# Two issuing queues instead of one for the experts' weight pieces of a two-block transformer kernel

## The chip, the core and the metric

The kernel runs on one core of a Trainium2 chip. The time is device microseconds of one execution; the comparison is between the kernel before and the kernel with one change, by the median of several runs. "Span" is the time from the first to the last instruction in a profiled execution.

## The reference, cut to what matters

Two blocks are computed for 256 tokens of width 1024 in float32. The first mixes tokens in four branches and ends in a dense feed-forward layer; the second has attention, and ends in a mixture of 16 experts of hidden width 512. Only the experts matter here:

```
def hier_moe(h, w_rg, b_rg, w_re, b_re, w1, w3, w2):
    ...
    gates = jnp.einsum('tk,tke->et', w_top, one_hot(eid, N_EXPERTS))
    def expert_step(acc, xs):
        w1e, w3e, w2e, ge = xs            # gate, up, down weights of one expert
        y = (jax.nn.silu(t @ w1e) * (t @ w3e)) @ w2e
        return acc + ge[:, None] * y, None
    acc, _ = lax.scan(expert_step, jnp.zeros_like(t), (w1, w3, w2, gates))
```

Each token goes to two experts of one group. The weights of one expert are 1024x512 (gate), 1024x512 (up) and 512x1024 (down), 2 MB each, and all 16 experts are read whole: 96 MB.

## The kernel before

All weights stream from HBM in pieces of 1 MB (128 partitions x 2048 values). Up to the experts a ring of four places (`ring`) holds them; SyncE asks for the pieces in order, and ScalarE, VectorE and GpSimd split most of them into two parts (`w_hi`, `w_lo`, line 427) for the products. GpSimd also computes the inverse roots of the norms (line 587) and issues a few loads of its own (line 580), among them the 1 MB of `ctx`.

For the experts, places grow to 13 (`LATE_RING`): nine (`late_ring`) lie over `w_hi`, `w_lo` and `acts`, which are free once the product with `w_out_2` ("out2") is done, and four are those of `ring`, free when the last modulation pieces ("mod_g2") are used. `plan_late` lists the 96 pieces in the order in which TensorE uses them: expert e's gate, up, gate, up (first halves of the contraction, then second halves), then the two down pieces of expert e-1. Piece f goes to place f % 13.

SyncE walks that list (lines 546 to 556). Before the first piece it waits for out2; before pieces 9 to 12, for the last use of the ring's place; from piece 13 on, for `late_used`, which TensorE raises by one for every piece it has used, in the same order: piece f waits for f - 12 pieces used. Each transfer raises a semaphore of its place by 16 when it lands (`late_landed`), and TensorE waits for that before it uses the piece (`late_wait`).

TensorE takes the experts one after another. For each: gate and up products (lines 1118 and 1119), tokens gathered for a later group (line 1102), the hidden rows of the expert before turned (line 1135), a part of the sum over experts (line 1159), and the down product of the expert before (line 1149). After expert 15's gate and up products its own hidden rows, down product and sum follow, then the last norm and the stores. Expert weights are not split: each is one product in float32. An extra path for crowded experts exists; it is entered only when an expert has more tokens than its window, and the trace does not show it.

In GpSimd's list, the loads of constants, the splitting of out2's pieces and the two roots of the norm ahead of the experts ("x4") come last, followed only by the two roots of the last norm.

Of the kernel before, what the change touches and what calls it, by code (L numbers as in the profile page):

```python
# [48 lines left out]
RING = 4  # L49
LATE_RING = 13  # L50
# [159 lines left out]
def block_pair_kernel(nc, a, out):  # L210
    chunks = plan_chunks(a)
    pieces, units, units_of = plan_units(chunks)
# [8 lines left out]
    with ctx:  # L221
# [5 lines left out]
        def sem(name):  # L227
            if name not in sems:
                sems[name] = ctx.enter_context(nc.semaphore(name))
            return sems[name]  # L230
# [154 lines left out]
        def late_raw(f):  # L385

            slot = f % LATE_RING
            buf, slot = (late, slot) if slot < LATE_RING - RING else (ring, slot - (LATE_RING - RING))
            v = buf[:, slot * SLOT:(slot + 1) * SLOT]
            k = 2 if late_order[f][0] == "down" else 4  # L390
            return v.rearrange("p (k n) -> p k n", k=k)

        late_landed = [sem(f"late_landed{slot}") for slot in range(LATE_RING)]

        def late_wait(eng, f):
            eng.wait_ge(late_landed[f % LATE_RING], 16 * (f // LATE_RING + 1))

        late_used = sem("late_used")

# [120 lines left out]
        def whole_chunk(half, k=KT):  # L520
            v = ring[:, half * KT * COL:(half + 1) * KT * COL]
            return v.rearrange("p (k n) -> p k n", k=k)

        @block.sync
        def _(sp):
            for n, (first, count) in ROWS.items():
                v = a[n]
                if n == "w_conv":
                    v = v[0].rearrange("k (j p) -> (k j) p", p=P)
                elif len(v.shape) == 1:  # L530
                    v = v.rearrange("(j p) -> j p", p=P)
                else:
                    v = v[0].rearrange("(j p) -> j p", p=P)
                sp.dma_start(VROWS[first:first + count, :], v).then_inc(sem("vec_rows"), 16)
            sp.dma_start(WS, a["w_spatial"][0].rearrange("g t s -> t g s")).then_inc(sem("ws_in"), 16)
            for i, q in enumerate(pieces):
                if i >= RING:
                    for u in pieces[i - RING]["units"]:
                        if units[u]["maker"]:
                            sp.wait_ge(lo_made[units[u]["maker"]], units[u]["lo"] + 1)  # L540
                        else:
                            sp.wait_ge(*last_product(units[u]["chunk"]))
                src = chunks[q["chunk"]][1][:, q["k0"]:q["k0"] + q["ks"], :]
                sp.dma_start(raw(i), src).then_inc(landed[i % RING], 16)

            for f, (name, e, n) in enumerate(late_order):
                if f == 0:
                    for c in index["out2"]:
                        sp.wait_ge(*last_product(c))
                if LATE_RING - RING <= f < LATE_RING:  # L550
                    last_here = [q for i, q in enumerate(pieces) if i % RING == f - (LATE_RING - RING)][-1]
                    sp.wait_ge(*last_product(last_here["chunk"]))
                if f >= LATE_RING:
                    sp.wait_ge(late_used, f - LATE_RING + 1)
                k = 2 if name == "down" else 4
                sp.dma_start(late_raw(f), expert_weights[name, e][:, k * n:k * (n + 1), :]).then_inc(late_landed[f % LATE_RING], 16)

            sp.wait_ge(sem("crowded_ready"), 1)
            again = sp.value_load(crowded[0:1, 0:1], min_val=0, max_val=1)
            with sp.If(again == 1):  # L560
                sp.wait_ge(late_used, len(late_order))
                for i in range(TT * NEXP):
                    e = i % NEXP
                    if i >= 1:
                        sp.wait_ge(sem("rest_down"), i)
                    sp.dma_start(whole_chunk(0), expert_weights["gate", e]).then_inc(sem("rest_in"), 16)
                    sp.dma_start(whole_chunk(1), expert_weights["up", e]).then_inc(sem("rest_in"), 16)
                    sp.wait_ge(sem("rest_up"), i + 1)
                    sp.dma_start(whole_chunk(0, 4), expert_weights["down", e]).then_inc(sem("rest_in"), 16)

            for t in range(TT):
                sp.wait_ge(sem("out_ready"), t + 1)
                sp.dma_start(out[0, t * P:(t + 1) * P, :], XN3[:, t, :]).then_inc(sem("out_sent"), 16)
            sp.wait_ge(sem("out_sent"), 16 * TT)


        @block.gpsimd
        def _(pool):
            def load(dst, src, name, n=16):
                pool.dma_start(dst, src).then_inc(sem(name), n)  # L580

            roots = [0]

            def root(v):
                roots[0] += 1
                pool.wait_ge(sem("var_ready"), roots[0])
                nc.gpsimd.tensor_tensor(v, v, half_root[:, 0:v.shape[1]], ALU.pow).then_inc(sem("root_ready"), 1)  # L587

            def norm_roots(name):
                for t in range(TT):  # L590
                    j = 2 * NORM[name] + t
                    root(rs[:, j:j + 1])

            pool.memset(half_root[:, :], -0.5).then_inc(sem("exponent"), 1)
            pool.memset(XC[:, :, 0:2], 0.0).then_inc(sem("pad_ready"), 1)
            pool.wait_ge(sem("exponent"), 1)
            norm_roots("x1")
            load(lnw[:, 0, :], a["gmlp_ln_g"].partition_broadcast(P), "small")
            load(lnw[:, 1, :], a["gmlp_ln_b"].partition_broadcast(P), "small")
            load(qk_g[:, 0, :], a["fox_q_norm_g"].partition_broadcast(P), "small")  # L600
            load(qk_g[:, 1, :], a["fox_k_norm_g"].partition_broadcast(P), "small")
            for g in range(4):
                h = 64 * (g % 2)
                load(bs[h:h + 64, g // 2, :], a["b_spatial"][0, g:g + 1, :].partition_broadcast(64), "small")
            load(bf[:, :], a["fox_forget_b"].partition_broadcast(P), "small")
            for j, n in enumerate(("lam_q1_2", "lam_k1_2", "lam_q2_2", "lam_k2_2")):
                load(lamv[:, j, :], a[n].partition_broadcast(P), "small2")
            load(rb[:, 0:4], a["b_router_group_2"].partition_broadcast(P), "small2")
            load(rb[:, 4:20], a["b_router_expert_2"].partition_broadcast(P), "small2")
            at_unit = [0]  # L610

            def lo_up_to(u):
                while at_unit[0] <= u:
                    if units[at_unit[0]]["maker"] == "pool":
                        make_lo(pool, at_unit[0])
                    at_unit[0] += 1

            def end_of(name, c=-1):
                return units_of[index[name][c]][-1]

            lo_up_to(end_of("in", 2) + 3)
            root(gm[:, 2:4])
            lo_up_to(end_of("in", 5))
            root(fs[:, 40:56])
            lo_up_to(end_of("gate", 6))
            pool.wait_ge(sem("branch_T"), 2)
            load(CTX, a["ctx_2"][0].rearrange("(t p) d -> p t d", p=P), "ctx_in")
            lo_up_to(end_of("out1", 0))
            norm_roots("ctx")
            lo_up_to(end_of("kc", 0))  # L630
            norm_roots("x2")
            lo_up_to(end_of("vc", 0))
            norm_roots("x3")
            lo_up_to(end_of("g2"))
            lo_up_to(end_of("fo"))
            root(ds[:, 32:48])

            pool.wait_ge(sem("heads_rows"), HEADS2 * TT)
            load(BM[:, 0, :], a["b_mod_2"][:, 2 * D:3 * D].partition_broadcast(P), "late_in")
            load(BM[:, 1, :], a["b_mod_2"][:, 5 * D:6 * D].partition_broadcast(P), "late_in")  # L640
            load(FINAL, a["final_g_2"].rearrange("(o n) -> o n", o=1).partition_broadcast(P), "late_in")
            load(wr[:, :, 0:4], a["w_router_group_2"][0].rearrange("(k p) n -> p k n", p=P), "late_in")
            load(wr[:, :, 4:20], a["w_router_expert_2"][0].rearrange("(k p) n -> p k n", p=P), "late_in")
            load(IOTA, a["tables"][:, RESIDENT:RESIDENT + GROUP_SLOTS], "late_in")

            lo_up_to(end_of("out2"))
            norm_roots("x4")
            lo_up_to(len(units) - 1)
            norm_roots("last")


# [1483 lines left out]
```

## Time and profile before

| | us |
|---|---|
| median of three runs (1126.93, 1128.56, 1128.66) | 1128.56 |
| the profiled execution, its own time | 1126.78 |
| its span | 1124.8 |

| engine | busy us | share of the span |
|---|---|---|
| TensorE products | 1013.9 | 90% |
| VectorE | 496.8 | 44% |
| ScalarE | 406.0 | 36% |
| GpSimd | 385.7 | 34% |

The shares are means over stages with different limits, so the stage that the change touches has to be read by itself: the experts, from about 834 us (first piece asked for) to the end. There the rows below give, by stretch, the busy time of each engine, the granted TensorE clock, the share of the DMA engines and their rate; a share a little above 1.00 means that the engines' packets overlap and that they are full. "SPq" and "POOL DMA_DIRECT2D" rows are the asks for transfers, and a time to landing counts from the ask.

### The profile page before, as it was taken

Reading aid. Unit: us, or ns where it says so; the run is one execution under the profiler, and the core shown is the slowest. Engines: PE = TensorE matmul, PEld = TensorE weight load, DVE = VectorE, ACT = ScalarE, POOL = GpSimd, SP = SyncE. Lnnn points to the kernel's source line nnn. Section 1 sums busy time; section 2 is a strip of 40 time slices with the busy share of each in tenths; the row PEclk is TensorE's granted clock in tenths of the full one; section 3 lists DMA queues with packets and bytes.
Section 4 is the critical chain, followed back from the end, with each engine's and each line's share of the span. In section 5 each row is a group of like instructions: output and inputs, shape, how many; then the busy total and the mean of one; then the engine's idle time right before and its main releaser. Section 6 shows DMA issues by size and latency. Waiting matters only on the chain.

```text
span 1124.8 us, 13781 instructions
## 1 busy us (share of the span) xinstructions
PE 1013.9 (90%) x5553; PEld 740.2 (66%) x5553; DVE 496.8 (44%) x628; ACT 406.0 (36%) x597; POOL 385.7 (34%) x187
## 2 busy tenths in 40 slices
PE   3998799967999999998799989986988999999884
PEld 3997687845999988987698746664665334443221
DVE  4468741471355544545327238754553222222214
ACT  4444754512554333434534425543322111111001
POOL 3579573833720000002678915446640000000000
PEclk9999899988899999999999999998996999999998
DMA  9545341655555665664354612235489999999991
GB/s 323 182 149 189 112 157 68 225 189 211 199 188 187 242 244 177 236 218 156 113 188 152 196 64 92 96 102 192 138 291 387 341 392 393 395 395 392 393 395 45
DMA packets 113247, 247.60 MB, mean 220 GB/s; under 512 B 4231, under 2 KB 7950, under 8 KB 113054
## 3 DMA queue, kind: packets, MB, share of 16 engines
q1 hardware_dynamic: 111438, 240.47, 60.7%
q0 software_dynamic: 1328, 3.44, 1.1%
q10 hardware_dynamic: 416, 2.77, 0.6%
q8 instruction: 47, 0.77, 0.3%
q14 instruction: 18, 0.15, 0.0%
HBM read 245.62 MB, written 1.05 MB: 219 GB/s over the span
## 4 chain that ended last, share of the span: by engine, by line
PE 76%; DVE 9%; DMA 5%; ACT 4%; issue 3%; POOL 2%; SPq 0%; POOLq 0%; ACTq 0%; DVEq 0%
PE gemm_ps L1118 8%; PE gemm_ps L698 7%; PE gemm_ps L699 7%; PE gemm_ps L700 7%; PE gemm_ps L702 7%; PE gemm_ps L703 7%; PE gemm_ps L704 7%; PE gemm_ps L1149 4%; DMA ring<-in_w_exp_up_dram 3%; PE mix_ps L1159 2%; PE gemm_ps L1102 2%; PE mix_ps L698 2%; PE mix_ps L699 2%; PE mix_ps L700 2%; PE gemm_ps L876 1%
## 5 line engine op out<-in xcount | busy, mean ns | idle before, releaser
L427 POOL TENSOR_TENSOR w_lo<-ring,w_hi 128x1024 fp32r<-128x1024 f32 (+1 forms) x144 | 359.0, 2520 | 413.5 <-ACT w_hi L421 413.2
L421 ACT ACTIVATE w_hi<-ring 128x1024 fp32r<-128x1024 f32 (+2 forms) x222 | 227.2, 1035 | 279.7 <-PE gemm_ps L704 93.5
L698 PE MATMUL gemm_ps<-w_hi,acts 128*128 128x512 f32 (+2 forms) x448 | 178.4, 398 | 24.1 <-POOL w_lo L427 10.7
L702 PE MATMUL gemm_ps<-acts,w_hi 128*128 128x256 f32 x640 | 185.0, 289 | 3.5 <-DVE acts L1614 2.1
L703 PE MATMUL gemm_ps<-acts,w_hi 128*128 128x256 f32 x640 | 181.8, 284 | 0.0
L704 PE MATMUL gemm_ps<-acts,w_lo 128*128 128x256 f32 x640 | 181.7, 284 | 0.0
L699 PE MATMUL gemm_ps<-w_lo,acts 128*128 128x512 f32 (+2 forms) x448 | 173.0, 386 | 0.0
L700 PE MATMUL gemm_ps<-w_hi,acts 128*128 128x512 f32 (+2 forms) x448 | 172.8, 386 | 0.0
L427 DVE TENSOR_TENSOR w_lo<-ring,w_hi 128x1024 fp32r<-128x1024 f32 (+1 forms) x78 | 90.6, 1170 | 103.9 <-ACT w_hi L421 103.7
L702 PEld LDWEIGHTS gemm_ps<-acts,w_hi 128*128 128x128 f32 x640 | 123.5, 193 | 9.1 <-issue 6.6
L703 PEld LDWEIGHTS gemm_ps<-acts,w_hi 128*128 128x128 f32 x640 | 123.6, 193 | 1.3 <-issue 1.2
L704 PEld LDWEIGHTS gemm_ps<-acts,w_lo 128*128 128x128 f32 x640 | 123.5, 193 | 0.0
L587 POOL TENSOR_TENSOR st<-st,half_root 128x1 f32<-128x1 f32 (+2 forms) x15 | 13.2, 880 | 320.4 <-DVE st L2110 279.4
L698 PEld LDWEIGHTS gemm_ps<-w_hi,acts 128*128 128x128 f32 x448 | 86.7, 193 | 45.4 <-ACT w_hi L421 15.0
L700 PEld LDWEIGHTS gemm_ps<-w_hi,acts 128*128 128x128 f32 x448 | 86.4, 193 | 17.2
L699 PEld LDWEIGHTS gemm_ps<-w_lo,acts 128*128 128x128 f32 x448 | 86.9, 194 | 16.0 <-issue 0.7
L1118 PE MATMUL gemm_ps<-late_ring,arena 128*64 128x512 f32 x176 | 78.2, 593 | 5.4 <-issue 4.1
L1119 PE MATMUL gemm_ps<-late_ring,arena 128*64 128x512 f32 x184 | 81.9, 594 | 0.0
L1118 PEld LDWEIGHTS gemm_ps<-late_ring,arena 128*64 128x64 f32 x176 | 23.6, 137 | 56.1 <-issue 55.8
L1527 ACT ACTIVATE arena<-gemm_ps 64x512 f32<-64x512 f32 x16 | 9.4, 589 | 108.8 <-PE gemm_ps L1119 108.8
L2057 DVE COPY arena<-gemm_ps 64x512 f32<-64x512 f32 x16 | 11.1, 694 | 75.0 <-PE gemm_ps L1149 75.0
L1149 PE MATMUL gemm_ps<-late_ring,arena 128*64 128x512 f32 x184 | 42.3, 599 | 1.8 <-ACT arena L1513 1.8
(321 smaller groups left out, 1352.0 us busy)
## 6 DMA issues: line engine op xcount, KB each, us to landing
ring<-in_w_in_dram SPq DMA_DIRECT2D x56, 1024.0 KB, 5.2
ring<-in_w_mod_dram SPq DMA_DIRECT2D x24, 1024.0 KB, 5.2
late_ring<-in_w_exp_up_dram SPq DMA_DIRECT2D x23, 1024.0 KB, 14.3
late_ring<-in_w_exp_down_dram SPq DMA_DIRECT2D x23, 1024.0 KB, 14.1
late_ring<-in_w_exp_gate_dram SPq DMA_DIRECT2D x22, 1024.0 KB, 15.3
ring<-in_w_ffn_in_dram SPq DMA_DIRECT2D x20, 1024.0 KB, 5.1
ring<-in_w_ffn_out_dram SPq DMA_DIRECT2D x11, 1024.0 KB, 9.4
ring<-in_w_exp_gate_dram SPq DMA_DIRECT2D x10, 1024.0 KB, 15.3
```

Of the source, the lines that this page charges most:

```text
L421: nc.scalar.activation(part(w_hi, u), raw_unit(u), ACT.Copy).then_inc(hi_made, 1)
L427: eng.tensor_tensor(part(w_lo, u), raw_unit(u), part(w_hi, u), ALU.subtract).then_inc(lo_made[unit["maker"]], 1)
L698: mm(dst, xh, wh, start=a_, stop=False, skip_group_check=True)
L699: mm(dst, xh, wl, start=False, stop=False, skip_group_check=True)
L700: last = mm(dst, xl, wh, start=False, stop=b_, skip_group_check=True)
L702: mm(dst, wh, xh, start=a_, stop=False, skip_group_check=True)
L703: mm(dst, wh, xl, start=False, stop=False, skip_group_check=True)
L704: last = mm(dst, wl, xh, start=False, stop=b_, skip_group_check=True)
L1102: last = mm(dst[:, i * GROUP_SLOTS:(i + 1) * GROUP_SLOTS], XN3[:, t, k * P:(k + 1) * P], PICK[:, g % 2, t, :], start=(t == 0), stop=(t == ...
L1118: gates = mm(up_bank(e)[0:WIN, :], slots, late_raw(fg)[:, k % 4, :], start=(k == 0), stop=(k == KT - 1), skip_group_check=True)
L1119: ups = mm(up_bank(e)[WIN:P, :], slots, late_raw(fu)[:, k % 4, :], start=(k == 0), stop=(k == KT - 1), skip_group_check=True)
L1149: last = mm(DOWN[half * WIN:(half + 1) * WIN, :], h, late_raw(f)[:, k % 2, half * COL:(half + 1) * COL], start=(k == 0), stop=(k == 3), sk ...
```

## The change

The 32 down pieces are asked for by GpSimd on its own queue, the 64 gate and up pieces by SyncE. Both walk the same list with the same conditions and skip what is not theirs (`load_late`); each waits for out2 first. Since two queues now raise the signals of a place, every place has two semaphores, `late_landed` for gate and up pieces and `down_landed` for down pieces, and the count that TensorE waits for is that of the pieces of the same kind in the place so far. GpSimd's loop stands behind the x4 roots and before the last two roots.

```
+        down_landed = [sem(f"down_landed{slot}") for slot in range(LATE_RING)]
+
+        def landed_late(f):
+            return (down_landed if late_order[f][0] == "down" else late_landed)[f % LATE_RING]
+
         def late_wait(eng, f):
-            eng.wait_ge(late_landed[f % LATE_RING], 16 * (f // LATE_RING + 1))
+            eng.wait_ge(landed_late(f), 16 * sum(landed_late(g) is landed_late(f) for g in range(f % LATE_RING, f + 1, LATE_RING)))
...
+        def load_late(eng, names):
+
+            for c in index["out2"]:
+                eng.wait_ge(*last_product(c))
+            for f, (name, e, n) in enumerate(late_order):
+                if name not in names:
+                    continue
+                if LATE_RING - RING <= f < LATE_RING:
+                    last_here = [q for i, q in enumerate(pieces) if i % RING == f - (LATE_RING - RING)][-1]
+                    eng.wait_ge(*last_product(last_here["chunk"]))
+                if f >= LATE_RING:
+                    eng.wait_ge(late_used, f - LATE_RING + 1)
+                k = 2 if name == "down" else 4
+                eng.dma_start(late_raw(f), expert_weights[name, e][:, k * n:k * (n + 1), :]).then_inc(landed_late(f), 16)
...
-            for f, (name, e, n) in enumerate(late_order):
-                if f == 0:
-                    for c in index["out2"]:
-                        sp.wait_ge(*last_product(c))
...
-                sp.dma_start(late_raw(f), expert_weights[name, e][:, k * n:k * (n + 1), :]).then_inc(late_landed[f % LATE_RING], 16)
+            load_late(sp, ("gate", "up"))
...
             norm_roots("x4")
             lo_up_to(len(units) - 1)
+            load_late(pool, ("down",))
             norm_roots("last")
```

The end of SyncE's list of expert pieces before, where the last asks for experts 13 to 15 stand (`exp_gate`, `exp_up` and `exp_down` are the weights, `late_ring` and `ring` the places):

```order
L556 DMA late_ring<-in_w_exp_down_dram 128x2x1024 [waits late_used]
L556 DMA ring<-in_w_exp_down_dram 128x2x1024 [waits late_used]
L556 DMA ring<-in_w_exp_gate_dram 128x4x512 [waits late_used]
L556 DMA ring<-in_w_exp_up_dram 128x4x512 [waits late_used]
L556 DMA ring<-in_w_exp_gate_dram 128x4x512 [waits late_used]
L556 DMA late_ring<-in_w_exp_up_dram 128x4x512 [waits late_used]
L556 DMA late_ring<-in_w_exp_down_dram 128x2x1024 [waits late_used] x4
L559 TENSOR_LOAD crowded [waits crowded_ready]
```

The same end of SyncE's list now:

```order
L542 DMA late_ring<-in_w_exp_gate_dram 128x4x512 [waits late_used]
L542 DMA late_ring<-in_w_exp_up_dram 128x4x512 [waits late_used]
L542 DMA ring<-in_w_exp_gate_dram 128x4x512 [waits late_used]
L542 DMA ring<-in_w_exp_up_dram 128x4x512 [waits late_used]
L542 DMA ring<-in_w_exp_gate_dram 128x4x512 [waits late_used]
L542 DMA late_ring<-in_w_exp_up_dram 128x4x512 [waits late_used]
L569 TENSOR_LOAD crowded [waits crowded_ready]
```

The four down pieces behind expert 15's last up piece, and all others, have left SyncE's list; its last ask is now that up piece.

The end of GpSimd's list before (`half_root` marks the roots):

```order
L580 DMA arena<-in_w_router_group_dram 128x8x4
L580 DMA arena<-in_w_router_expert_dram 128x8x16
L580 DMA arena<-in_tables_dram 128x256
L427 TENSOR_TENSOR w_lo<-ring,w_hi 128x1024 [waits hi_made] x16
L587 TENSOR_TENSOR st<-st,half_root 128x1 [waits var_ready] x4
L221 UNCONDITIONAL_BRANCH
```

And from the same place on now, up to the twelfth down piece; 20 more down pieces and the last two roots follow:

```order
L590 DMA arena<-in_tables_dram 128x256
L432 TENSOR_TENSOR w_lo<-ring,w_hi 128x1024 [waits hi_made] x16
L597 TENSOR_TENSOR st<-st,half_root 128x1 [waits var_ready] x2
L542 DMA late_ring<-in_w_exp_down_dram 128x2x1024 [waits pair0_made,pair1_made]
L542 DMA ring<-in_w_exp_down_dram 128x2x1024 [waits pair1_made]
L542 DMA late_ring<-in_w_exp_down_dram 128x2x1024 [waits late_used] x8
L542 DMA ring<-in_w_exp_down_dram 128x2x1024 [waits late_used]
```

The down pieces stand between the two pairs of roots, with the same waits as before.

## Rows read from the trace of the kernel before

**Rows 1.** The page: the span and 40 equal slices of it (28.1 us each).

```profile
span 1124.8 us, 13781 instructions
...
DMA  9545341655555665664354612235489999999991
GB/s 323 182 149 189 112 157 68 225 189 211 199 188 187 242 244 177 236 218 156 113 188 152 196 64 92 96 102 192 138 291 387 341 392 393 395 395 392 393 395 45
```

**Rows 2.** Busy time by stretch, in the experts' stage, with its header.

```profile
core 0: us, PE busy (x) PEld busy (x) DVE busy (x) ACT busy (x) POOL busy (x), PEclk, DMA share, GB/s
...
869.00:874.00 5.00, 5.00 (x23) 1.65 (x23) 2.91 (x10) 2.49 (x5) 0.00 (x0) 1.00 0.52 193
880.00:1030.00 150.00, 148.21 (x659) 59.98 (x656) 33.14 (x80) 22.74 (x42) 0.00 (x0) 1.00 1.04 394
1030.00:1090.00 60.00, 51.04 (x216) 17.74 (x216) 11.10 (x27) 5.15 (x9) 0.00 (x0) 1.00 1.04 394
```

**Rows 3.** TensorE's waits, 1030 to 1125 us: in total, times, longest.

```profile
PE gemm_ps L1118 <- issue: 5.7, 4, 1.6
...
PE gemm_ps L1118 <- DMA late_ring<-in_w_exp_up_dram: 1.3, 1, 1.3
```

**Rows 4.** TensorE in order of time, 1044 to 1125 us: start, duration, instruction.

```profile
1072.28 0.61 PE L1118 MATMUL gemm_ps<-late_ring,arena 128*64 128x512 f32 x1 [1.61 <-issue]
...
1080.74 1.89 PE L1149 MATMUL gemm_ps<-ring,arena 128*64 128x512 f32 x8
1082.97 0.61 PE L1118 MATMUL gemm_ps<-ring,arena 128*64 128x512 f32 x1 [0.35 <-DMA ring<-in_w_exp_up_dram]
...
1088.23 0.61 PE L1118 MATMUL gemm_ps<-ring,arena 128*64 128x512 f32 x1 [1.60 <-issue]
...
1104.63 3.65 PE L1149 MATMUL gemm_ps<-late_ring,arena 128*64 128x512 f32 x16
```

**Rows 5.** SyncE's asks in order of time, 830 to 1125 us.

```profile
873.76 0.37 SPq L556 DMA_DIRECT2D late_ring<-in_w_exp_up_dram  x1
...
1073.80 2.46 SPq L556 DMA_DIRECT2D late_ring<-in_w_exp_up_dram  x1
```

**Rows 6.** Last up piece, last down piece: ask to landing; down asks, first and last start.

```profile
late_ring<-in_w_exp_up_dram SPq DMA_DIRECT2D x1, 1024.0 KB, 14.3
...
late_ring<-in_w_exp_down_dram SPq DMA_DIRECT2D x1, 1024.0 KB, 16.2
...
L556 SPq DMA_DIRECT2D late_ring<-in_w_exp_down_dram x23: 367/1730/2626, 847.9 to 1082.1; - x23
```

**Rows 7.** By stretch: gate and up pieces alone (840 us), down pieces alone (1092 us).

```profile
840.00:850.00 10.00, 9.50 (x58) 7.22 (x58) 3.62 (x10) 2.26 (x4) 0.00 (x0) 0.74 1.04 385
...
1092.00:1094.00 2.00, 2.00 (x8) 0.73 (x9) 1.27 (x3) 0.52 (x1) 0.00 (x0) 1.00 1.03 412
```

**Rows 8.** The ctx load: ask, landings (last: branch piece alone), queues 196-210 us, stretch.

```profile
L580 POOL DMA_DIRECT2D arena<-in_ctx_dram x1: 761/761/761, 196.8 to 196.8; - x1
...
arena<-in_ctx_dram POOLq DMA_DIRECT2D x1, 1024.0 KB, 8.9
ring<-in_w_branch_dram SPq DMA_DIRECT2D x1, 1024.0 KB, 7.6
...
ring<-in_w_branch_dram SPq DMA_DIRECT2D x1, 1024.0 KB, 5.1
...
q1 hardware_dynamic: 1244, 2.48, 52.9%
q0 software_dynamic: 272, 1.05, 18.3%
...
200.00:203.00 3.00, 3.00 (x21) 2.66 (x20) 1.69 (x1) 1.55 (x2) 3.00 (x2) 1.00 1.04 414
```

**Rows 9.** By stretch: GpSimd's queue alone, with loads of constants.

```profile
773.00:774.00 1.00, 0.27 (x4) 0.23 (x8) 1.00 (x3) 0.00 (x0) 1.00 (x1) 0.50 1.13 405
```

**Rows 10.** GpSimd in order of time: the second of the x4 roots.

```profile
839.03 0.55 POOL L587 TENSOR_TENSOR st<-st,half_root 128x1 f32<-128x1 f32 x1 [0.93 <-DVE st L1572]
```

More of the change, by code:

```diff
@@ L544, in _ @@
                 sp.dma_start(raw(i), src).then_inc(landed[i % RING], 16)
-            for f, (name, e, n) in enumerate(late_order):
-                if f == 0:
-                    for c in index["out2"]:
-                        sp.wait_ge(*last_product(c))
[L550 to L555, printed above, removed]
-                sp.dma_start(late_raw(f), expert_weights[name, e][:, k * n:k * (n + 1), :]).then_inc(late_landed[f % LATE_RING], 16)
+            load_late(sp, ("gate", "up"))
             sp.wait_ge(sem("crowded_ready"), 1)
```

## The prediction

> **What bounds it now.** I read the 40 slices first. From about slice 30 on, the DMA rate stands near 392 GB/s and stays there until slice 39 [rows 1]; that is the experts' stage. The busy time by stretch then says the same more sharply: from 880 to 1030 us and from 1030 to 1090 us the 16 DMA engines are at a share of 1.04 with 394 GB/s in both, while TensorE falls from 148.21 of 150 us to 51.04 of 60 [rows 2]. So TensorE keeps up until about 1030 us on the head start of 13 filled places, and after that it follows the transfers. The waits of TensorE after 1030 us agree: four of 1.6 us at most marked "issue" and one of 1.3 us on an up piece, all in front of the gate and up products at L1118 [rows 3]; each of these comes before a half expert.
>
> The bytes give the end of the transfers. There are 96 pieces of 1024 KB (1.0486 MB). Number them 0 to 95 in the order of late_order: expert e's gate and up pieces are 6e-2 to 6e+1, the down pieces of expert e-1 are 6e+2 and 6e+3. The first 13 fill the places; piece 13 is asked for at 873.76 us [rows 5], when the first places come free (the DMA share is 0.52 in 869 to 874 us, its only pause [rows 2]). The other 83 pieces at 394 GB/s take 83 x 1.0486 / 0.394 = 220.9 us, which ends near 1096 to 1097 us with 2 us for the start. The last piece, a down piece, is asked for at 1082.1 us and lands 16.2 us later, at 1098.3 us [rows 6].
>
> But that landing is not what the end waits for. The last up piece (number 91) is asked for at 1073.80 us [rows 5] and lands 14.3 us later, at 1088.1 us [rows 6]; the second half of expert 15 starts at 1088.23 us [rows 4]. From there to the end of the span (1124.8 us) no wait on a transfer stands: expert 15's down product starts at 1104.63 us [rows 4], 6.3 us after its last piece. So the end is the landing of piece 91 plus 36.6 us of work, and the four down pieces behind it (10.2 us of transfer, 1088.1 to 1098.3 us) lie wholly under that work. This cover is what the change touches.
>
> **The change, part by part.** The same 96 transfers are issued, with the same shapes, into the same places, each still held back until its place has been used. SyncE loses 32 asks and GpSimd gains 32. The issue of such a transfer on GpSimd took 761 ns once (the ctx load, the same 128x2x1024 shape) [rows 8]: 32 x 0.76 = 24 us on an engine that has nothing to do there but the last two roots, which wait for the end of the work and stand behind asks that are long done by then. Cost 0; without that idle engine it would be up to 24 us. The first down ask stands behind the x4 root, issued at 839.03 us [rows 10]; piece 8 is used only behind expert 1's gate and up products (expert 0's had not ended at 873.76), so that costs nothing. PE's waits change their semaphore, not their number: 0. SyncE's asks move up in its list; what is freed there is no bound, since its asks stand 14.3 us before landing [rows 6], behind a full queue. 0.
>
> What is left is order. Before, one queue lands pieces in the order of use. Now GpSimd's queue holds only down pieces and asks for each as soon as its place is free, up to 13 pieces ahead, while SyncE's queue holds the two thirds that are gate and up. Where both have work, they share the engines. The ctx load is the one place where this shows: asked for together with a branch piece of SyncE, it landed after 8.9 us and the branch piece after 7.6, against 5.1 for a branch piece alone [rows 8]. The branch piece was 2.5 us late, about the time of one piece (1.0486 MB at 412 GB/s is 2.55 us), so in its lifetime the other queue moved about as many bytes: half each. Down pieces need a third of the bytes, so with half on offer they run ahead to the limit of the places, and gate and up pieces fall behind by what the down pieces gained.
>
> What does that do to the last up piece? The last down piece, 95, needs 83 pieces used, which is the first gate piece of expert 14; in the profile that is before 1072.28 us [rows 4]. Even 10 us later, at 1082.5 us, two down pieces at half share take 2 x 5.1 us plus 2.4 us to start (5.1 us of a lone landing less 2.7 of transfer) and land by 1095 us. So the last thing to land is now up piece 91, and it lands when all bytes have: 1098.3 instead of 1088.1 us, +10.2 us. The engines don't run dry on the way: when TensorE waits for the second half of expert e, asks are allowed up to piece 6e+12, and nine of those outstanding are gate and up pieces, 24 us of transfer. So the end of all bytes stays where it is, if the rate does.
>
> Two terms remain. First, TensorE's own pace between the second half of expert 14 and that of expert 15: 1082.63 - 1072.28 = 10.35 us to the end of the down product [rows 4], and 3.45 us for the first half of 15, 13.8 us in all. The transfers in that stretch are four gate and up pieces at 385 GB/s [rows 7], 10.9 us, plus what is left of two down pieces. At half share that is 1 to 1.5 pieces, 13.4 to 14.7 us, so the slip is 0 to 0.4 us; taken as 0. If no down piece is left it is 13.8 - 10.9 = 2.9 us. Second, the rate with two queues, over the 224.5 us from 873.76 to 1098.3. GpSimd's queue alone moved 405 GB/s with 4 KB rows [rows 9], SyncE's down pieces alone 412 [rows 7]; that is no loss beyond 2%, on a third of the bytes: up to 1.5 us. With both queues at work it was 414 GB/s over 3 us [rows 8], where half at 385 and half at 412 would give 398: a gain of up to 4%, 9 us. But short stretches of a nearly idle memory are not a sustained rate, and I take 0 between -9 and +1.5 (and up to +6.7, 3%, as a guess at contention). The granted clock is 1.00 in 1030 to 1090 us with TensorE already waiting [rows 2], so its products should cost the same with the waits moved earlier.
>
> The Trainium skill, "DMA: Bandwidth & Descriptors", section "Queues, rings and completion order", says that each DMA engine takes turns between its queues a packet at a time. By that rule and the packet sizes here (next part) down pieces would get two thirds and not half.
>
> The sum: 1126.78 us (the profiled execution's own time) + 10.2 = 1137.0. The median of the three runs shown, 1128.56, is 1.8 us above that execution, so by the median it would be 1138.8. I put the forecast at 1138.0, between the two.
>
> **Rivals.** (a) Turns by packet. In the stretch of the ctx load GpSimd's 272 packets carried 1.05 MB (3.9 KB each), SyncE's 1244 carried 2.48 MB (2.0 KB each) [rows 8]; turns one by one would give down pieces two thirds. Then the last down piece lands about with up piece 89 and the slip is the full 2.9 us: 1126.78 + 13.1 = 1139.9, by the median 1141.7. Against it: the ctx load landed after the branch piece, not before it.
>
> (b) The other side, faster: two queues keep the engines fuller. Each percent of rate is 2.2 us over 224.5 us; the change breaks even at 10.2 / 224.5 = 4.5%, that is at 412 GB/s sustained in place of 394. At 6% the time is 1126.78 + 10.2 - 13.5 = 1123.5 (1125.3 by the median). For it: the 414 GB/s. Against: the share of 1.04 in the experts' stage [rows 2] is that of busy engines, and it is 1.04 in those 3 us too. The skill's same page, section "Issuing engines are not separate DMA queues", holds that all issuers' transfers run on the same 16 engines; by it the rate would not rise.
>
> (c) GpSimd's queue gets less than the third it needs. Then six down pieces land last; the second piece of expert 13 at 1098.3 - 4 x 2.55 = 1088.1 us instead of before 1080.74, so expert 15's first half starts near 1090.0 and its second near 1093.5: +5.2 us, 1132.0.
>
> (d) It doesn't do what it says: the queues land pieces in about the old order, since asks are bound by the freeing of places. Then the time is 1127 to 1129. Against: SyncE's asks stand 14 us deep in a full queue, so the places are free before they are asked for.
>
> (e) The mixed rate is 3% lower: 1126.78 + 10.2 + 6.7 = 1143.7 (1145.5).
>
> **How the numbers follow.** Forecast at half share 0.62, (a) 0.14, (b) beyond 4.5% 0.06, (c) 0.05, (d) 0.06, (e) 0.07. A measurement here tells about 0.2%, 2.3 us, from no change. Slower takes the forecast, (a), (c) and (e): 0.88. Of (b) I count 0.05 as faster and 0.01 as same, with (d): same 0.07, faster 0.05. The range 1130.5 to 1145 takes in the forecast with a rate 3% higher (1138.8 - 6.7 = 1132), (a), (c) and most of (e), and leaves out (b) and (d).
>
> **What would show it.** Right: the last transfer to land is the last up piece, near 1098 us; the last down pieces land some us before it; TensorE's waits before L1118 start well before 1030 us (near 980 us) and none stands on a down piece; 36 to 37 us from expert 15's second half to the end; 394 GB/s throughout. Wrong: a rate of 405 GB/s or more, waits on down pieces, or the last up piece landing near 1088 us. A down piece's time from ask to landing near 8 us rather than 14 would show the sharing.

## The result, and the profile after

The changed kernel takes 1137.90 us (median of four runs, 1136.77 to 1141.09), the kernel before 1127.74 us (median of four, 1123.98 to 1128.66). The ratio estimated from the runs is 1.0106, with a 95% interval of 1.0080 to 1.0132 (the two medians alone give 1.0090): slower, by 10.2 us in the medians. The forecast was 1138.0 us.

The page of the changed kernel, in the form of [rows 1], and its two queues, SyncE's (q1) and GpSimd's (q0), with packets, MB, and time of the packets as a share of 16 engines' span:

```profile
span 1136.8 us, 13782 instructions
...
DMA  9545352655565665664355613236489999999970
GB/s 320 180 148 187 97 166 71 222 172 203 197 206 182 232 246 178 237 222 148 112 186 164 204 40 111 75 111 211 153 290 361 398 395 395 394 394 393 394 279 39
...
q1 hardware_dynamic: 102734, 206.91, 52.6%
...
q0 software_dynamic: 10032, 36.99, 8.6%
```

The rate in the experts' stage is what it was in [rows 1]. The busy time by stretch says it again, against [rows 2] (us; busy time and count of TensorE's products, its weight loads, VectorE, ScalarE, GpSimd; granted clock, DMA share, GB/s):

```profile
880.00:1030.00 150.00, 142.71 (x630) 58.40 (x628) 32.65 (x79) 22.99 (x42) 14.37 (x21) 1.00 1.04 395
1030.00:1090.00 60.00, 50.41 (x207) 17.75 (x204) 10.10 (x24) 5.14 (x9) 6.31 (x9) 0.94 1.04 395
```

Same rate, same full engines; but TensorE idles 7.3 us between 880 and 1030 us, where it idled 1.8. Its waits from 900 us to the end, beside [rows 3] (total, times, longest), and then TensorE in order of time, beside [rows 4]:

```profile
PE gemm_ps L1129 <- issue: 14.6, 6, 4.6
```

```profile
973.01 0.61 PE L1129 MATMUL gemm_ps<-late_ring,arena 128*64 128x512 f32 x1 [2.05 <-issue]
1005.71 0.61 PE L1129 MATMUL gemm_ps<-late_ring,arena 128*64 128x512 f32 x1 [3.33 <-issue]
1036.83 0.61 PE L1129 MATMUL gemm_ps<-late_ring,arena 128*64 128x512 f32 x1 [2.10 <-issue]
...
1068.89 0.61 PE L1129 MATMUL gemm_ps<-late_ring,arena 128*64 128x512 f32 x1 [2.28 <-issue]
...
1086.29 1.09 PE L1129 MATMUL gemm_ps<-late_ring,arena 128*64 128x512 f32 x1 [4.60 <-issue]
...
1101.65 0.61 PE L1129 MATMUL gemm_ps<-ring,arena 128*64 128x512 f32 x1 [0.25 <-issue]
```

All six stand in front of gate and up products; in front of a down product (L1160) TensorE waits once, 0.9 us for ScalarE, and never for a transfer. The page writes "issue" where it sees no releaser; that the last of these waits was for a piece shows in the landing of the last up piece, 1101.5 us (below). That wait stands before the second half of expert 15, which starts at 1101.65 us; in [rows 4] that half starts at 1088.23. SyncE's asks, beside [rows 5]: piece 13, and the last two:

```profile
877.16 0.37 SPq L542 DMA_DIRECT2D late_ring<-in_w_exp_up_dram  x1
...
1075.35 7.55 SPq L542 DMA_DIRECT2D ring<-in_w_exp_gate_dram  x1
1082.94 7.23 SPq L542 DMA_DIRECT2D late_ring<-in_w_exp_up_dram  x1
```

GpSimd's asks, the last four down pieces:

```profile
1072.86 0.71 POOL L542 DMA_DIRECT2D late_ring<-in_w_exp_down_dram  x1 [10.37 <-PE gemm_ps L1130]
1076.85 0.71 POOL L542 DMA_DIRECT2D late_ring<-in_w_exp_down_dram  x1 [3.28 <-PE gemm_ps L1160]
1078.57 0.71 POOL L542 DMA_DIRECT2D late_ring<-in_w_exp_down_dram  x1 [1.00 <-PE gemm_ps L1160]
1081.99 0.71 POOL L542 DMA_DIRECT2D late_ring<-in_w_exp_down_dram  x1 [2.70 <-PE gemm_ps L1130]
```

And the landings of the last down and the last up piece, as in [rows 6] (KB, us from ask to landing):

```profile
late_ring<-in_w_exp_down_dram POOLq DMA_DIRECT2D x1, 1024.0 KB, 11.9
late_ring<-in_w_exp_up_dram SPq DMA_DIRECT2D x1, 1024.0 KB, 18.6
```

The last down piece lands at 1081.99 + 11.9 = 1093.9 us, the last up piece at 1082.94 + 18.6 = 1101.5 us. Before, it was 1098.3 and 1088.1: the order of the two has turned round.

**Where the 12.0 us between the two spans lie.** Piece 13 is asked for at 877.16 us instead of 873.76: 3.4 us come before the stretch that the change is meant to touch. They look like scatter and not like the change: in the profiles of nine kernels that differ little up to there (before, after and seven of the experiments), piece 13 is asked for between 871.5 and 878.9 us, and the latest of them, last4_held, has every ask up to there where the kernel before has it. From piece 13 to the second half of expert 15 it is 224.5 us instead of 214.5: +10.0. From there to the end, 35.2 instead of 36.6. The middle stretch is therefore the one in which kernels are compared here by one profile each, and the table below gives it ("stretch") with what lies behind it. How far the stretch itself scatters from run to run was not measured.

### The profile page after: what moved, and what is told of

Its sections match the earlier page's. It is cut to its first block, busy times and chain, and to the rows that moved or that the text cites. A ratio compares the mean times of both kernels' runs of the same rounds, so it can differ in the third digit from the quotient of the medians.

```text
span 1136.8 us, 13782 instructions
## 1 busy us (share of the span) xinstructions
PE 1015.5 (89%) x5553; PEld 740.5 (65%) x5553; DVE 486.6 (43%) x628; ACT 405.8 (36%) x597; POOL 408.1 (36%) x219
## 4 chain that ended last, share of the span: by engine, by line
PE 79%; DVE 10%; issue 4%; ACT 3%; DMA 2%; POOL 1%; SPq 0%; POOLq 0%; DVEq 0%; ACTq 0%
PE gemm_ps L1129 10%; PE gemm_ps L709 7%; PE gemm_ps L713 7%; PE gemm_ps L710 7%; PE gemm_ps L711 7%; PE gemm_ps L714 7%; PE gemm_ps L715 7%; PE gemm_ps L1160 5%; PE mix_ps L1170 2%; PE gemm_ps L1113 2%; PE mix_ps L709 2%; PE mix_ps L710 2%; PE mix_ps L711 2%; DVE arena L1699 2%; PE gemm_ps L887 1%
## 5 line engine op out<-in xcount | busy, mean ns | idle before, releaser
L1129 PE MATMUL gemm_ps<-late_ring,arena 128*64 128x512 f32 x176 | 81.4, 612 | 14.4 <-issue 14.4
L1130 PE MATMUL gemm_ps<-late_ring,arena 128*64 128x512 f32 x184 | 85.3, 613 | 0.0
L542 POOL DMA_DIRECT2D late_ring<-in_w_exp_down_dram x23 | 16.7, 725 | 163.2 <-PE gemm_ps L1130 120.1
L1160 PE MATMUL gemm_ps<-late_ring,arena 128*64 128x512 f32 x184 | 42.3, 599 | 1.8 <-ACT arena L1524 1.8
```

Of the source, the lines that this page charges most:

```text
L1129: gates = mm(up_bank(e)[0:WIN, :], slots, late_raw(fg)[:, k % 4, :], start=(k == 0), stop=(k == KT - 1), skip_group_check=True)
L1130: ups = mm(up_bank(e)[WIN:P, :], slots, late_raw(fu)[:, k % 4, :], start=(k == 0), stop=(k == KT - 1), skip_group_check=True)
L1160: last = mm(DOWN[half * WIN:(half + 1) * WIN, :], h, late_raw(f)[:, k % 2, half * COL:(half + 1) * COL], start=(k == 0), stop=(k == 3), sk ...
```

## Experiments

Ratios are to the kernel before, timed on the same chip. The kernels from last4_gpsimd to up_gpsimd are the changed kernel, in which `load_late` and `landed_late` ask a predicate `on_gpsimd(job)` which pieces go by GpSimd's queue; SyncE asks for the rest. The code lines below are that predicate's last line, in which they differ; last4_held has one wait more.

| kernel | on GpSimd's queue | ratio, 95% interval | stretch us, against before | behind it, us |
|---|---|---|---|---|
| before | none | 1 | 214.5 | 36.6 |
| the change | 32 down pieces | 1.0106 [1.0080, 1.0132] | 224.5, +10.0 | 35.2 |
| last4_gpsimd | the last four | 1.0104 [1.0078, 1.0131] | 224.8, +10.3 | 36.2 |
| last2_gpsimd | the last two | 1.0038 [1.0021, 1.0056] | 219.6, +5.2 | 36.4 |
| first24_gpsimd | the first 24 | 1.0016 [0.9997, 1.0034] | 214.9, +0.4 | 37.6 |
| all_gpsimd | all 96 pieces | 1.0023 [1.0005, 1.0041] | 215.6, +1.2 | 34.7 |
| last4_held | the last four, held back | 1.0015 [0.9998, 1.0032] | 214.2, -0.2 | 38.7 |
| first28_gpsimd | the first 28 | 1.0062 [1.0039, 1.0084] | 217.2, +2.7 | 37.7 |
| up_gpsimd | 32 up pieces | 1.0052 [1.0036, 1.0068] | 217.2, +2.8 | 37.6 |
| rows4k | none; 4 KB rows | 0.9962 [0.9948, 0.9976] | 206.0, -8.4 | 36.4 |
| rows4k_down | 32 down pieces; 4 KB rows | 1.0087 [1.0055, 1.0118] | 216.2, +1.7 | 39.5 |

What lies behind the stretch is the same work in all of them, yet it takes 34.7 to 39.5 us. Most of the difference is the clock granted there: the last down product takes 3.65 us before and in the change, and 4.31 to 4.41 in first24_gpsimd, first28_gpsimd, last4_held, up_gpsimd and rows4k_down, where the granted clock around it is lower (0.67 from 1101 to 1111.5 us in first24_gpsimd, 1.00 over the same work in the change). A ratio holds this part too, so it can lie above what the stretch says.

The theory: the rate is the same, and the loss is that the four down pieces which lay behind the last up piece now lie ahead of it. The first rival: a cost of each piece on the second queue, or of two queues at work, spread over the whole stage.

**The last four down pieces alone.**

```
+            return name == "down" and e >= 14
```

> Only the last four down pieces (experts 14 and 15, pieces 92 to 95) are asked for by GpSimd; the other 28 go back to SyncE's list. Theory (order): these four are the ones that move ahead of the last up piece, so the whole loss is here: the last up piece lands when all bytes have, +10.2 us over before, about 1138 us, ratio 1.009 (1.007 to 1.011). Rival (a cost of each transfer on GpSimd's queue, or a lower rate with two queues, spread over 32 pieces): 4/32 of 10.2 us, +1.3 us, ratio 1.001.

Measured: 1.0104, as the theory has it. Four pieces of 32 are enough for the whole loss. TensorE in that kernel:

```profile
1078.20 1.00 PE L1133 MATMUL gemm_ps<-late_ring,arena 128*64 128x512 f32 x1 [4.93 <-issue]
...
1096.65 0.61 PE L1133 MATMUL gemm_ps<-ring,arena 128*64 128x512 f32 x1 [1.54 <-issue]
```

Until 1058.8 us this kernel has one queue at work and the old order; the second half of expert 15 starts 224.8 us after piece 13 all the same.

**The last two alone**, half the dose:

```
+            return name == "down" and e >= 15
```

> Only the two down pieces of expert 15 are asked for by GpSimd. Theory (order): two pieces of 2.55 us move ahead of the last up piece: +5.1 us, ratio 1.0045 (1.003 to 1.006). Rival (cost per piece on GpSimd's queue): 2/32 of 10.2 us, +0.6 us, ratio 1.0006.

Measured: 1.0038, and the stretch +5.2 us, the time of two pieces. The loss goes with the number of pieces that overtake the last up piece.

**The first 24 alone**, most of the change without its end:

```
+            return name == "down" and e < 12
```

> GpSimd asks for the down pieces of experts 0 to 11 (24 of 32), SyncE for the last eight behind the gate and up pieces as before. Theory (order): the end of the list is in the old order again; the last up piece lands near where it did before and the four last down pieces lie under the work behind it: 0 to +1 us, ratio 1.000 to 1.001, although TensorE waits earlier, in the middle of the stage. Rival (cost per piece): 24/32 of 10.2 us, +7.7 us, ratio 1.007.

Measured: 1.0016 [0.9997, 1.0034]. Two queues worked side by side for three quarters of the stage and TensorE waited 7.1 us on gate and up pieces, much as long as before [rows 3] but earlier; yet the stretch is only 0.4 us longer. The engines stayed full (394 GB/s) and the last pieces come in order again, so the early waits take the place of the late ones. Busy time by stretch of that kernel, the columns as above; TensorE has caught up after 1030 us:

```profile
880.00:1030.00 150.00, 141.08 (x614) 57.13 (x612) 31.80 (x77) 22.27 (x41) 13.56 (x19) 0.99 1.04 394
1030.00:1090.00 60.00, 58.78 (x258) 20.75 (x256) 12.49 (x29) 6.32 (x11) 0.71 (x1) 1.00 1.04 393
```

**All 96 pieces on GpSimd's queue**, one queue again, but the other one:

```
+            return True
```

> All 96 pieces are asked for by GpSimd, in the old order, SyncE for none. Theory (order): one queue lands them in the order of use again; the first ask is about 5 us later (behind the x4 roots), which the pause in front of the first expert covers mostly: 0 to +2 us, ratio 1.000 to 1.002; 394 GB/s. Rival (GpSimd's transfers are dearer): three times as many as in the change, +10 to +30 us, ratio 1.009 to 1.027.

Measured: 1.0023, stretch +1.2 us. So it is not GpSimd's way of issuing that costs; that rival would have had three times as many pieces to show itself.

**The last four, held back** until the last up piece has landed, before GpSimd asks for them:

```
+            return name == "down" and e >= 14
...
+            late_wait(pool, late_at["up", NEXP - 1, 1])
             load_late(pool, on_gpsimd)
```

> As in last4_gpsimd, the last four down pieces are asked for by GpSimd, but only when the last up piece has landed. Theory (order): the same pieces on the same queue cost little once they can't run ahead: the last up piece lands near 1088 us in the clock of the kernel before, the four pieces then land one after another from about 5 us later on, the second one some 1 to 2 us after TensorE is ready for it: +1 to +3 us, ratio 1.001 to 1.003. Rival (the four transfers on GpSimd's queue are slow in themselves): as last4_gpsimd, ratio 1.010.

Measured: 1.0015 [0.9998, 1.0032], stretch -0.2 us. Same queue, same pieces, and only the order put right: the loss in the stretch is gone. The price of holding them back lies behind it, where this kernel takes 38.7 us instead of 36.6; 0.8 us of that are waits of TensorE for these pieces, most of the rest is the lower clock named under the table:

```profile
PE gemm_ps L1165 <- DMA late_ring<-in_w_exp_down_dram: 0.8, 2, 0.5
```

This run rules out that the four transfers are slow in themselves, since they are the same on the same queue. It doesn't speak against contention, since SyncE's queue is empty when they move; against that stand first24_gpsimd and the rate, 395 GB/s with two queues.

**The first 28.**

```
+            return name == "down" and e < 14
```

> GpSimd asks for the first 28 down pieces, SyncE for the last four. Theory (order alone): the last up piece lands where it did before, 0 to +1 us, ratio 1.000 to 1.001. Theory with TensorE's own pace (the second term of the prediction): down pieces 86 and 87 of expert 13 run ahead, so the second half of expert 14 lands later, TensorE needs 13.8 us from there to the second half of 15 and gets only 10.9 us of transfers: +3 to +4.5 us, ratio 1.003 to 1.004, with no wait on a transfer before the last half expert. Rival (cost per piece on GpSimd's queue): 28/32 of 10.2 us, +8.9 us, ratio 1.008.

Measured: 1.0062 [1.0039, 1.0084], stretch +2.7 us. The stretch is near the price put on TensorE's own pace. The ratio lies above it, and the rival's 1.008 is inside its interval, so this run by itself doesn't rule the rival out; first24_gpsimd does (0.4 us, where the rival had 7.7). The seven runs fall into two groups, three at 1128 to 1129 and four from 1132 to 1136 us, which the one profile (a run of the first group) doesn't explain: that stays open. What the profile shows is the pace: the last wait before gate and up products is

```profile
1075.04 0.61 PE L1133 MATMUL gemm_ps<-late_ring,arena 128*64 128x512 f32 x1 [0.60 <-issue]
```

and from there to the end TensorE waits for no gate or up piece, so it has no later wait in which lost time could be made good.

**The up pieces instead of the down pieces.**

```
+            return name == "up"
```

> GpSimd asks for the 32 up pieces, SyncE for gate and down pieces. As many transfers on GpSimd's queue as in the change, but now up pieces run ahead; the last to land are the last four down pieces on SyncE's queue, as before. Theory (order): the last gate piece, not the last up piece, decides, and lands near 1088 us as before; the stretch before it holds less, so TensorE's own pace adds some: 0 to +4 us, ratio 1.000 to 1.004. Rival (32 transfers on GpSimd's queue cost what the change cost): +10.2 us, ratio 1.009.

Measured: 1.0052 [1.0036, 1.0068], stretch +2.8 us and 1.0 us behind it. The stretch is inside the 0 to 4 us expected, the ratio above 1.004. TensorE takes gate and up products in turns, so an up piece that runs ahead of its gate piece doesn't help, and waits move to gate pieces; the four down pieces at the end of SyncE's list stay last. From TensorE's waits:

```profile
PE gemm_ps L1133 <- DMA late_ring<-in_w_exp_gate_dram: 2.0, 3, 1.0
```

A price per piece (32, as in the change) would have given 1.009.

**Longer rows, one queue.** The bound that the profile names is the rate of the engines. Gate and up pieces are read in 2 KB rows at 385 GB/s, down pieces in 4 KB rows at 412 [rows 7]. Here a place holds gate and up rows in pairs, with the order of the contraction index changed to match:

```
-        whole["gate", e] = gate[e].rearrange("(k p) n -> p k n", p=P)
-        whole["up", e] = up[e].rearrange("(k p) n -> p k n", p=P)
+        whole["gate", e] = gate[e].rearrange("(j p i) n -> p j (i n)", p=P, i=2)
+        whole["up", e] = up[e].rearrange("(j p i) n -> p j (i n)", p=P, i=2)
```

> The kernel before, one queue, all pieces on SyncE. Only the rows change: a gate or up piece puts two neighbouring rows of 2 KB in one partition, so it moves in runs of 4 KB like a down piece; the contraction index is permuted to match wherever tokens' features meet these weights (turned tokens, gathered tokens, router weights, modulation columns). Theory (the end is the time of all bytes): gate and up pieces rise from 385 toward 410 GB/s, 64 pieces at 2.56 in place of 2.72 us save 10 us; the last up piece lands near 1078 us and TensorE's own pace (13 to 14.4 us for an expert) is then as late: -7 to -10 us, ratio 0.991 to 0.994. Rival (the stage is bound by something other than the bytes' rate, or short runs don't set the rate): no change, ratio 1.000.

Measured: 1121.66 us, ratio 0.9962 [0.9948, 0.9976]: faster than both kernels, by less than expected. In the stage the gain is there (stretch -8.4 us), and the bound has passed to TensorE: from 1030 to 1090 us it is busy 58.28 us, where [rows 2] have 51.04, and it waits once before gate and up products:

```profile
1030.00:1090.00 60.00, 58.28 (x252) 20.76 (x248) 12.73 (x31) 6.33 (x11) 0.00 (x0) 1.00 1.03 409
```

```profile
PE gemm_ps L1135 <- issue: 0.5, 1, 0.5
```

Only half of the gain reaches the whole time (4.1 us between the medians). In the profile, piece 13 is asked for 4.9 us later than before, which is inside the scatter above. Three more small loads stand at the start, and the first product with weights begins at 23.14 instead of 21.85 us; where the rest goes was not settled.

**Longer rows and the change together.** By now the traces had shown something else about the two queues, which the next section takes up: while both have work, they move equal packets and not equal bytes. Here both queues have packets of 4 KB. Against the changed kernel, besides the rows as above:

```
-                k = 2 if name == "down" else 4
-                eng.dma_start(late_raw(f), expert_weights[name, e][:, k * n:k * (n + 1), :]).then_inc(landed_late(f), 16)
+                eng.dma_start(late_raw(f, 2), expert_weights[name, e][:, 2 * n:2 * (n + 1), :]).then_inc(landed_late(f), 16)
```

> The kernel with gate and up pieces in 4 KB runs, and now the 32 down pieces on GpSimd's queue as in the change. Two questions. First, how the two queues share. In the trace of the changed kernel, from 1077 to 1092 us both queues had work all the time, and GpSimd's moved 1020 packets with 3.98 MB, SyncE's 1029 packets with 2.04 MB: equal packets, so two thirds of the bytes. Theory (turns by packet): with 4 KB packets on both queues each gets half of the bytes, 204 GB/s of 409, in every stretch where both have work. Rival (GpSimd's queue is favoured whatever the packets): it keeps two thirds, 273 GB/s. Second, the time. With one queue the transfers of this kernel no longer hold TensorE up (one wait of 0.5 us, at 1084.69 us). Theory (the end is the landing of the last up piece, behind all bytes): 83 pieces at 409 GB/s from 878.65 us end near 1093.5 us instead of 1084.7, so +8.8 us against 1121.7: 1130.5 us, 0.3 to 0.7% over the kernel before. Rival (a kernel whose TensorE is the bound hides the order): 1121.7 to 1123, 0.3% under it.

Measured: 1135.73 us, ratio 1.0087 [1.0055, 1.0118]. The packets first: in the changed kernel, and then in this one, from 1077 to 1092 us, where both queues have work throughout (packets, MB, share):

```profile
q0 software_dynamic: 1020, 3.98, 67.1%
q1 hardware_dynamic: 1029, 2.04, 36.2%
```

```profile
q0 software_dynamic: 805, 3.10, 51.7%
q1 hardware_dynamic: 792, 3.05, 51.0%
```

Equal packets both times: 3.9 KB against 2.0 KB gives two thirds of the bytes to GpSimd's queue, 3.9 against 3.9 gives half. The theory of turns by packet holds, the rival falls. On the time: a kernel whose TensorE is nearly the bound pays for the order just as much. The stretch is 10.2 us longer than in rows4k (8.8 expected), and the last wait has grown from 0.5 to

```profile
1094.43 1.09 PE L1146 MATMUL gemm_ps<-ring,arena 128*64 128x512 f32 x1 [3.60 <-issue]
```

From there to the end it is 39.5 us, where rows4k has 36.4. Most of that is the clock: the products above take 1.06 to 1.09 us instead of 0.59 for the first 2.6 us, which costs 1.3 us, and the last sum over experts and down product take 3.62 and 4.31 us instead of 3.39 and 3.65. With the stretch 1.4 us above what was expected, these are the larger part of why the ratio lies above the 0.3 to 0.7% expected.

## Why the prediction was right, point by point

The one term of the sum, 10.2 us, was measured as 10.0 us in the stretch. That the median, 1137.90, meets the forecast of 1138.0 to 0.1 us is luck: the four runs lie between 1136.77 and 1141.09, and between the two profiles 3.4 us in front of the stretch and 1.4 us behind it, of which nothing was forecast, work against each other.

**The bound and what lies behind it: right.** The end is the landing of piece 91 plus the work behind it. It landed at 1101.5 us; less the 3.4 us by which the stage began later, that is 1098.1, where 1098.3 was predicted. The work behind it took 35.2 us, not the 36 to 37 named as a sign: the sum over experts in front of the last down product, with the small product ahead of it, ran at full clock here (1.96 us from 1114.74, granted clock 1.00) and mostly at the lower level before (3.21 us from 1101.49, granted clock 0.57).

**What is asked where: right.** GpSimd's asks took 0.71 to 0.76 us, and sending all 96 pieces that way cost 0.2%. SyncE's fewer asks freed nothing: its last up piece is asked for 205.8 us after piece 13, where it was 200.0 before, the last two asks by themselves taking 7.55 and 7.23 us. TensorE's waits for other signals cost nothing that shows.

**The share of the queues: wrong, and the forecast came out right in spite of it.** The step read half each from the ctx load: it landed 8.9 us after its ask, and a branch piece was late by one piece's time [rows 8]. The row can't carry that, because a time to landing holds the start as well. In the changed kernel a down piece is asked for at 1042.49 us and GpSimd's queue moves no packet until after 1046 us; in the next 4 us it has moved its 1.04 MB (packets and MB from 1042 to 1046 us, then from 1046.5 to 1050.5):

```profile
q1 hardware_dynamic: 778, 1.54, 104.4%
```

```profile
q0 software_dynamic: 255, 1.04, 66.0%
q1 hardware_dynamic: 285, 0.57, 37.9%
```

So this down piece took about 4 us to start and 4 us at two thirds of the engines, and it landed after 8.8 us. Half a share behind the 2.4 us of start that the prediction took would give 7.5 us: too near to tell the two apart. The same was to be read in the trace of before, had the stretch been cut to where both queues had work, from 201 to 203 us:

```profile
q0 software_dynamic: 137, 0.56, 68.2%
q1 hardware_dynamic: 140, 0.26, 34.0%
```

Equal packets there too. The counts under rival (a), 272 and 1244, were those of a longer stretch in which SyncE's queue mostly worked alone. So rival (a)'s premise is what these traces show. The Trainium skill's section "Queues, rings and completion order" ("DMA: Bandwidth & Descriptors") has the engines take turns by packet; four windows here, in which the packets of the two queues are equal within 3%, agree. Its consequence, the full slip of 2.9 us, did not follow. It assumed that no down piece is left when the second half of expert 14 can start. The last four down pieces, asked for at 1072.86 to 1081.99 us, go one behind the other from about 1077 us on, and at 1086.3 us 2.46 of their 4.2 MB have moved. The 1.72 MB that are left are 1.6 pieces, where the prediction had 1 to 1.5 at half share, and 3.67 MB of gate and up pieces are still to come. The engines are full until about 1099 us, and the last piece lands 15.2 us behind 1086.3, against TensorE's pace of 13.8 us. Thus the transfers still end last, and the slip stays near 0.

**The slip by TensorE's pace: right, with a correction.** From 1086.29 to 1101.65 us it is 15.4 us, of which TensorE waited only 0.25 for the last piece, so the two ends met. It took more than 13.8 us because the clock stood at half for the first products after the 4.60 us wait (1.09 us each, above, where the others take 0.59 to 0.61). The granted clock from 1086.3 to 1088.9 us was 0.50. That is 1.3 us of lost speed which the step on the clock had put at nothing; here it lay beside the transfers, and in rows4k_down, where the long wait came last, it did not.

**The rate: right.** 395 GB/s against 394. The 414 GB/s of [rows 8], the case for rival (b), did not last: in 1077 to 1092 us, with both queues at work, it is 402, which two thirds at 412 and one third at 385 [rows 7] give, 403. What is above 395 there is below it where SyncE's queue carries gate and up pieces alone, so nothing is won over the stage. The Trainium skill's section "Issuing engines are not separate DMA queues" (same page) says that the transfers of all issuers run on the same 16 engines; the equal rates agree with it.

**Rivals (c), (d) and (e).** (c) and (d) fall by the landings: the last down piece lands 7.6 us before the last up piece, so the order has changed, and not the way of (c). (e) falls by the rate, which has not changed. Of the signs named, the first of the waits (973 us, near 980), none on a down piece, the rate, and the landing near 1098 (counted from piece 13) held; the 36 to 37 us to the end did not. "Near 8 us rather than 14 would show the sharing" was no test: the median here is 9.3 us, and both shares give it.

## What to carry to other kernels

When one queue already keeps the engines full, as here, a second one doesn't raise the rate; it decides whose bytes come first, and the queue with the smaller part of the work (here with the larger packets too) runs ahead. Before splitting a stream, look at what lies last in it: if those pieces are covered by work and the ones before them are not, the split turns that round, and the pieces at the end matter most (four of 32 made the whole loss, the first 24 next to none). Read a share from the packets of a stretch in which both queues have work, not from a time to landing.

## What the runs showed of the hardware

- GpSimd's queue formed packets of about 4 KB even from rows of 2 KB: with the up pieces on it (the kernel up_gpsimd, 1004 to 1012 us) it moved

```profile
q0 software_dynamic: 503, 1.99, 64.8%
q1 hardware_dynamic: 511, 1.09, 37.6%
```

  while SyncE's queue, with gate pieces of the same rows and few others, had packets of 2.1 KB. The rate followed the rows and not the packets: all 96 pieces in packets of 3.9 KB moved at 394 GB/s, and only longer rows brought 409.
- The granted clock was at its lower level (0.50 in the change from 1086.3 to 1088.9 us; products of 1.0 to 1.1 us instead of 0.6) right after waits of TensorE of 2.02 us (first28_gpsimd, at 967.29 us, with 10 us of full work at the upper level in front of it), 2.94 us (up_gpsimd), 3.60, 4.02, 4.60 and 4.93 us, and after one of 3.84 us (last2_gpsimd) from the third pair of products on. After waits of 2.05, 2.10, 2.28 and 3.33 us in the change (above) the whole half expert ran at the upper level. So the length of one wait alone does not tell.
- Kernels that hardly differ up to the experts' stage reached piece 13 between 871.5 and 878.9 us in their profiles. Differences of a few us can therefore be compared by one profile each only over a stretch that starts behind that.
